# Starting the second of two interleaved RWKV work streams a quarter of a slot later

## The edit

Thread 1 starts at slot 1.25 of `gates` in place of slot 1, so that each of its ticks has a position 0.25 slot behind the same tick of thread 0. Pace, ticks, instructions and buffers stay. Positions are still rounded up to the next place.

```diff
         rwkv = [Rwkv(th, taker(pieces[th])) for th in range(2)]
         for th in range(2):
-            rwkv[th].thread(at("gates", 0.25), 0.28)
+            rwkv[th].thread(at("gates", 0.25) + 0.25 * th, 0.28)
```

## The computation

```python
r = p_r + (_shift(p_r) - p_r) * mu_rkv[0]          # k and v in the same way
w = jnp.exp(-DECAY_SCALE * jax.nn.sigmoid((w0 + jnp.tanh(xw @ w1) @ w2)))
a = jax.nn.sigmoid(a0 + (xa @ a1) @ a2)
kk = kk / jnp.maximum(jnp.sqrt(jnp.sum(kk * kk, axis=-1, keepdims=True)), 1e-12)
k = k * (1.0 + (a - 1.0) * k_a)
def step(state, inp):                               # over the 256 tokens
    rt, wt, kt, vt, kkt, at = inp
    sa = jnp.einsum('bhvk,bhk->bhv', state, -kkt)
    state = (state * wt[:, :, None, :] + sa[..., None] * (kkt * at)[:, :, None, :]
             + vt[..., :, None] * kt[..., None, :])
    yt = jnp.einsum('bhvk,bhk->bhv', state, rt)
    return state, yt
...
y = (y - mean) * lax.rsqrt(var + GN_EPS)            # per head, then gain, bias and bonus
...
y_r = _rwkv7_mixer(...) * jax.nn.silu(z_r)
u_r = y_r @ w_branch_rwkv[l]
```

## Baseline

| | before |
|---|---|
| time, median of 3 runs | 3853.94 us (3851.61 to 3855.7) |
| the profiled execution | 3851.61 us, span 3849.9 us |
| TensorE busy over the span | 3606.8 us (94%) |
| VectorE busy | 2129.9 us (55%) |
| ScalarE busy | 1552.1 us (40%) |
| mean granted TensorE clock | 0.95 of full speed |

### Profiler output for the unedited kernel

How to read it: one execution, slowest core, us unless ns; L and a number is a source line. 1 busy time by engine, 2 the same in 40 slices (tenths; PEclk the granted TensorE clock), 3 DMA queues, 4 the chain that set the end, 5 groups by cost and what they waited for, 6 DMA issues and landing times.

```text
span 3849.9 us, 53665 instructions
## 1 busy us (share of the span) xinstructions
PE 3606.8 (94%) x22881; PEld 3116.8 (81%) x22881; DVE 2129.9 (55%) x3118; ACT 1552.1 (40%) x1981; POOL 28.4 (1%) x115
## 2 busy tenths in 40 slices
PE   7999989899979999999899999997985999999998
PEld 6887877777868878878788888887874888888887
DVE  4456655557546565556565456544544566546544
ACT  2454333334433445434344344433432444434432
POOL 1000000000000000000000000000000000000000
PEclk8999999999979999999899999997985999999998
DMA  5554433226524544546466566652540556566652
GB/s 160 175 164 144 136 100 101 98 96 206 186 68 156 183 147 151 153 125 190 133 186 191 187 187 187 190 186 88 175 153 1 175 153 187 187 187 186 194 186 88
DMA packets 586199, 591.46 MB, mean 154 GB/s; under 512 B 20759, under 2 KB 581223, under 8 KB 585448
## 3 DMA queue, kind: packets, MB, share of 16 engines
q1 hardware_dynamic: 585960, 588.04, 48.8%
HBM read 581.68 MB, written 6.32 MB: 153 GB/s over the span
## 4 chain that ended last, share of the span: by engine, by line
PE 87%; DVE 8%; ACT 3%; issue 1%; DMA 1%; SPq 0%; DVEq 0%; ACTq 0%
PE gp L1960 49%; PE gp L1966 26%; PE sidep L896 4%; PE sidep L430 3%; DVE w_parts L1895 2%; ACT w_parts L1888 1%; DVE high L449 1%; DVE low L449 0%; ACT lo_half L1644 0%; PE sidep L1415 0%; PE sidep L1414 0%; PE sidep L1115 0%; DVE smalls L91 0%; DVE smalls L92 0%; DMA high<-bias_rows 0%
## 5 line engine op out<-in xcount | busy, mean ns | idle before, releaser
L1895 DVE TENSOR_TENSOR w_parts<-ring,w_parts 128x1024 fp32r<-128x1024 f32 x1084 | 1326.8, 1225 | 1083.2 <-ACT w_parts L1888 1082.3
L1888 ACT ACTIVATE w_parts<-ring 128x1024 fp32r<-128x1024 f32 x1084 | 1145.4, 1057 | 1242.4 <-PE gp L1966 1242.2
L1960 PE MATMUL gp<-x_parts,w_parts 128*128 128x512 f32 x6112 | 1588.7, 401 | 35.3 <-DVE x_parts L459 13.4
L1960 PEld LDWEIGHTS gp<-x_parts,w_parts 128*128 128x128 f32 x6112 | 1111.8, 192 | 245.6 <-issue 26.7
L1966 PEld LDWEIGHTS gp<-x_parts,w_parts 128*128 128x128 f32 x6112 | 832.7, 191 | 65.5 <-DVE w_parts L1895 4.7
L1966 PE MATMUL gp<-x_parts,w_parts 128*128 128x256 f32 x6112 | 867.8, 285 | 2.9 <-DVE w_parts L1895 2.9
L1960 PE MATMUL gp<-ff_parts,w_parts 128*128 128x512 f32 x2560 | 649.1, 395 | 0.0
L1960 PEld LDWEIGHTS gp<-ff_parts,w_parts 128*128 128x128 f32 x2560 | 459.1, 188 | 87.6
L1966 PEld LDWEIGHTS gp<-ff_parts,w_parts 128*128 128x128 f32 x2560 | 350.5, 188 | 29.5
L1966 PE MATMUL gp<-ff_parts,w_parts 128*128 128x256 f32 x2560 | 358.7, 282 | 0.0
L1644 ACT ACTIVATE lo_half<-gp 128x512 f32<-128x512 f32 x247 | 147.6, 598 | 479.8 <-PE gp L1966 479.8
(11 more groups left out here) (334 smaller groups left out, 1656.4 us busy)
## 6 DMA issues: line engine op xcount, KB each, us to landing
ring<-w_in SPq DMA_DIRECT2D x220, 1024.0 KB, 5.2
ring<-w_ff SPq DMA_DIRECT2D x128, 1024.0 KB, 5.5
ring<-w_up SPq DMA_DIRECT2D x64, 1024.0 KB, 5.6
ring<-w_down SPq DMA_DIRECT2D x64, 1024.0 KB, 5.4
ring<-w_out SPq DMA_DIRECT2D x48, 1024.0 KB, 5.4
ring<-w_branch_rwkv SPq DMA_DIRECT2D x8, 1024.0 KB, 5.4
ring<-w_branch_attn SPq DMA_DIRECT2D x8, 1024.0 KB, 5.4
gate_scratch<-stage SPq DMA_DIRECT2D x16, 256.0 KB, 2.0
```

The source lines that it names most:

```text
L1888: act.activation(w_parts[:, q % PARTS, 0], ring[:, u % RING, SLOT * (q % 2):SLOT * (q % 2) + SLOT, :], ACT.Copy).then_inc(high_split, 1)
L1895: v.tensor_tensor(w_parts[:, q % PARTS, 1], ring[:, u % RING, SLOT * (q % 2):SLOT * (q % 2) + SLOT, :], w_parts[:, q % PARTS, 0].bitcast(F ...
L1960: pe.matmul(gp[:, k % 2, j, :, :], w_parts[:, q % PARTS, 0, c, j * P:(j + 1) * P], operand(s, b, SLOT * n + c), start=(n == 0 and c == 0), ...
```

## Forecast, written ahead of the run

TensorE was taken to bound the stretch, busy for 414.0 of 450 us with 36 us idle. Savings of 3 us (roots), 2 us (copies) and 2 us (other chains) made 7 us, giving 3847 us, range 3835 to 3859 us.

## Measured

Run time went up by 0.78%.

| | before | after |
|---|---|---|
| median | 3854.82 us (4 runs) | 3885.24 us (4 runs) |
| ratio to before, 95% interval | | 1.0078 [1.006, 1.0096] |
| span of the profiled execution | 3849.9 us | 3881.8 us |
| TensorE busy over the span | 3606.8 us | 3639.1 us |
| mean granted TensorE clock | 0.95 | 0.948 |

The kernel is some 30 us slower, outside the predicted range and on the other side of the time before. The longer time sits in the stretch beside the RWKV threads. Its end can be read from the first load that brings the gates back: it starts at 893.95 us before and at 925.45 us after, 31.5 us later.

The account below looks back on a forecast made before the run.

Parts of the forecast that it names:

- the example: At place 19, TensorE's 1.59 us wait for thread 1's inverse root falls to some 0.6 us: 1 us won.
- the roots: Eight places with inverse roots beside the threads: about five eased, two made worse, a net 3 us won.
- the copies after each chunk: TensorE's waits for the copies after each chunk, 6.2 us in nine: a third saved, 2 us.
- other chains: The decay and the chunk products: 2 us more won, an estimate in proportion to the other terms.
- The way to a slower time that it named: Shared waits become two, each with full latency; nine 0.7 us copies become eighteen, more at roots: some 10 us, 3864 us.
- The tail: The end of the threads' stretch: it doesn't move, as thread 1 ends near slot 75 of 80.

## Looking back

### Why the prediction was wrong

The prediction was that, with the two threads out of step, TensorE would wait less for each thread's chains, for 7 us in all, and that no other cost would come in. The kernel took 3885.24 us in place of 3854.82.

**The main cause, which the prediction left out: TensorE is interrupted 80 times more, which costs 20 to 25 of the 31.5 us by the estimate below.** It said that the change removes no instruction and counted only waits; an order in which side matmuls stand apart was taken to cost TensorE as much as one in which they stand together. It doesn't. In lockstep both threads' matmuls fall on the same place between weight matmuls and share one trip from the weight matmuls, which use the whole 128x128 array, to tiles of 64x64 and back. With the shift of 0.25 slot, thread 1's go to the next place in most cases, behind four or eight weight matmuls. The order of instructions has 369 interruptions of the weight matmuls in place of 289. In the trace, two groups of 16 matmuls cost 1.29 us together and 1.68 us apart, and TensorE's busy time beside the threads grew by 30.1 us with the same matmuls, while its idle time grew by 1.4 us.

That these trips are the cause was shown from both sides. With VectorE and ScalarE left in the shifted order, but the two threads' matmuls put on common places again, the kernel took 3856.77 us, the time before within the uncertainty (ratio 1.0006 [0.9996, 1.0015]). With 80 nearly empty trips to 64x64 tiles put into the kernel before, it took 3875.77 us, 21.8 us more, 0.27 us a trip; with 80 such matmuls on the whole array it took 3864.44 us, 0.13 us each. This is in line with the Trainium skill, page "TensorEngine Tiling (Array Packing)", section "Key Properties": "Changing tiling mode (not just tile) drains the TensorE". The runs agree that an interruption on 64x64 tiles costs more than one on the whole array, by 0.14 us a trip; that the engine drains is the page's account, which no run here shows by itself.

**The sum.** In the two profiled executions the stretch beside the threads differs by 31.5 us. 73 trips with tiles of 64 columns at 0.27 us and 7 others at 0.13 us make 20.6 us, an estimate that gives all 73 the price of a 64x64 tile. TensorE's clock stood at its lower level (1.2 GHz) for about 45 us of this stretch, 31 us before, by windows of 2.5 us; TensorE was busy for about 40 us of that, and for 30 us before. At that level weight matmuls start 0.43 us apart in place of 0.23, so 10 us more of them lose about 5 us. The additional idle time is 1.4 us. That makes 27 us. The last 4.5 may be the trips' too: the 0.27 us is counted after idle time had shrunk, by 9.6 us in the kernel with 80 empty trips, whose TensorE was busy for 0.38 us more a trip. Here idle time did not shrink, and the busy time that the clock leaves over, about 25 us, is 0.31 us a trip. So, as an estimate, 20 to 25 us go to the trips and the rest to clock and waits; no run here separates them more closely.

**The waits: right in the example, wrong in the total.** The prediction held that TensorE's wait for thread 1's inverse root would shrink from 1.59 to 0.6 us in a case that it followed through the places; it shrank to 0.47. Over the whole stretch it counted 3 us for the roots, 2 for the copies after each chunk and 2 for other chains. The roots gave 1.6 us (9.7 to 8.1) and the copies 2.7 (6.2 to 3.5). The other chains gave nothing: the waits for the first product of a head pair grew by 4.4 us (8.4 to 12.8), which takes back all that was won. The waits of TensorE for another engine came to 37.5 us in place of 36.0. The longest of those for a first product, in the changed kernel's timeline:

```profile
784.07 0.16 DVE L776 TENSOR_SCALAR smalls<-sidep 128x4 f32<-128x4 f32 x1
...
786.44 0.17 DVE L780 TENSOR_SCALAR smalls<-smalls 128x4 f32<-128x4 f32 x1
786.52 0.34 DVE L766 TENSOR_SCALAR low<-high,prm 128x256 f32<-128x256 f32 x1
...
786.92 1.23 PE L896 MATMUL sidep<-low 65*128 65x128 f32 x4 [5.10 <-DVE low L766]
...
788.65 3.46 PE L1960 MATMUL gp<-x_parts,w_parts 128*128 128x512 f32 x8
```

Thread 0, now ahead, has its next inverse root (784.07 to 786.5 us) in VectorE's queue in front of thread 1's first product at 786.52, for which TensorE stands still for 5.10 us; 2.45 of these are the root. Before the change the longest such wait was 2.7 us. The granted clock falls in this wait, as the windows around it show (columns: busy time of TensorE, its weight loads, VectorE, ScalarE, GpSimd, and the granted clock):

```profile
782.50:785.00 2.50, 0.00 (x0) 0.00 (x0) 2.26 (x9) 0.39 (x1) 0.00 (x0) 0.96 0.00 0
785.00:787.50 2.50, 0.58 (x2) 0.58 (x3) 2.19 (x12) 0.00 (x0) 0.00 (x0) 0.50 0.00 0
787.50:790.00 2.50, 2.50 (x10) 2.29 (x10) 2.43 (x6) 0.38 (x1) 0.00 (x0) 0.50 0.03 7
```

The grant falls to 0.50 while TensorE stands still, and the eight weight matmuls at 788.65 us start at that level: they take 3.46 us, where eight at full clock took 2.00. But such waits alone don't make the loss: with the matmuls back on common places the longest is 5.1 us as well, and the time is that of before. With a shift of 0.56 slot, which gives only 20 more interruptions, the kernel took 3865.0 us, 11 more than before; there the trips are about 4 us of it, the clock about 5 (10 us more of busy time at the lower level) and idle time 2.5, by the same estimates.

**The way to a slower time that it named** was that shared waits would become two separate ones, for 10 us. The direction came about, but not by that road: idle time grew by only 1.4 us, and the out-of-step order on VectorE and ScalarE, with the matmuls together, costs nothing that can be measured.

**The tail** did not set the time, as predicted: with the matmuls back on common places, and VectorE and ScalarE still shifted, the time before returns.

### What to carry to other kernels

Where an engine with little slack runs small side work between its main work, count how often it changes from one to the other, not only the instructions and the waits: the order of instructions gives that count before anything runs, and a price for one change can be read from the trace, as two groups together against two apart, or as busy time at an unchanged number of matmuls. Two side streams in lockstep may wait for each other's chains and still be the better order, because they share each change. When streams are to be put out of step, choose a shift by which their steps still meet on the same places, and look at what the leading stream puts in front of the lagging one on the engine that both use. That limits the loss and promises no win: none of the shifts tried here beat lockstep.

### What the runs showed of the hardware

A trip of TensorE from its 128x128 weight matmuls to a 64x64 fp32 tile and back lengthened the kernel by 0.27 us even with next to no work in it, and an interruption by a small fp32 matmul on the whole array by 0.13 us. The profile books the trips as busy time: with 80 more of them and next to no work TensorE was busy for 30.6 us more and idle for 9.6 us less. So busy time at an unchanged number of matmuls is where to look.
